# Hybrid encoder step: the recurrence unit woven over four channel tiles, parameters loaded as rows, and expert 0's tokens picked by one-hot products

### What does this kernel compute?

```python
def _rg_lru(u, h0, w_r, b_r, w_i, b_i, lam):
    r = sigmoid(einsum('bthi,hij->bthj', uh, w_r) + b_r)     # block-diagonal, 64x64
    i = sigmoid(einsum('bthi,hij->bthj', uh, w_i) + b_i)
    log_a = -RG_C * r * softplus(-lam)
    a = exp(log_a); mult = sqrt(-expm1(2.0 * log_a))
    h = _linear_scan(a, mult * i * u, h0)                    # u: causal conv of z_x, 4 taps
out_a = h * gelu(z_gate)

# experts: softmax router, best of 4 groups, top 2 of its 4 experts
for e in range(16):
    h = silu(xt @ w_gate[e]) * (xt @ w_up[e])
    y = y + combine[:, e:e + 1] * (h @ w_down[e])
```

### What does the change do?

It does six things.

1. Parameters are loaded as rows: nine DMAs from SP's queue put 60 rows of 128 words into `prow`; PE transposes them in one instruction and ACT copies them to `par`, of which `convw`, `lam` and the others are now views. POOL issues none.
2. Chunks 0 and 1 are regrouped: chunk 0 holds the four tiles of conv input, chunk 1 the four gate tiles. Chunk 0 is loaded in two halves, the row loads between them, and chunks 0 and 1 are rounded and subtracted in halves; PE waits for each half.
3. `lt`, `li`, `lq`, `lr` have two buffers, `gz` has four; `la` is gone (`ld` holds it) and the gated output stays in `lr`. `recur` is cut into `recur`, `lru_gate`, `lru_y_lo`, and all four engines get a new order by hand.
4. For expert 0, `first_of` and `onehot` (DVE) are made from the ranks, and PE multiplies `xtok` by `onehot` (40 products) straight into the banks of the transposed `xe`; `xe` is loaded from HBM from expert 1 on, after the scatter.
5. The load of `up` for expert 1 no longer waits for `xe`.
6. The ALPHA scaling moves from POOL to ACT, after `step(1)`.

The diff, cut to its core:

```diff
-        param_dmas = [
-            *[(convw[:, :, k], a["lru_conv_w"][0, k].rearrange("(j p) -> p j", p=P)) for k in range(CONV)],
...
+        def split_no(c):
+            return 2 * (c + 1) if c < 2 else c + 3
...
+            link(v.scalar_tensor_tensor(out=first_of[0:n, :], in0=lg[:, :, 0], scalar=1.0, in1=x[:, :, 0],
+                                        op0=ALU.add, op1=ALU.mult))
+            tt(onehot[0:n], iota1[0:n, :].rearrange("p (x c) -> p x c", x=1).to_broadcast([n, NT, CAP]),
+               first_of[0:n, :].rearrange("p (i x) -> p i x", x=1).to_broadcast([n, NT, CAP]),
+               ALU.is_equal).then_inc(s("chosen"), 1)
...
             load(0, 1, 1)
-            sp_.wait_ge(s("xe" + L), 16)
             load(1, 1, 1)
...
-            load_x(0)
             load_x(1)
-
-            for tiles, n in ((slice(0, NT - 1), TT), (slice(NT - 1, NT), TILES[-1][1])):
-                x = xtok[0:n, tiles, :]
-                nc.gpsimd.tensor_scalar(x, x, ALPHA, None, ALU.mult).then_inc(s("x_alpha"), 1)
             load_x(2)
...
             step(1, prev2=False)
+            act.wait_ge(s("xe" + L), 16)
+            for tiles, n in ((slice(0, NT - 1), TT), (slice(NT - 1, NT), TILES[-1][1])):
+                x = xtok[0:n, tiles, :]
+                sa.activation(x, x, ACT.Copy, scale=ALPHA).then_inc(s("x_alpha"), 1)
...
+            def xt_first():
+                pe.wait_ge(s("chosen"), 2 * l + 2)
+                for k in range(KT):
+                    for i, (t0, n) in enumerate(TILES):
+                        ins = te.matmul(ps[:, 4 + k // 4, P * (k % 4):P * (k % 4) + CAP], xtok[0:n, i, k:D:KT],
+                                        onehot[0:n, i, :], start=(i == 0), stop=(i == NT - 1))
+                ins.then_inc(s("p_xt" + L), 1)
...
-            load_chunk(0)
+            load_half(0)
+            for src_, at_, rows_ in par_rows:
+                sp_.dma_start(prow[at_:at_ + LRU_TILES * rows_, :], src_.rearrange("k (j p) -> (k j) p", p=P)
+                              ).then_inc(s("params"), 16)
+            load_half(1)
             load_chunk(1)
...
+            split_hi_half(0, 0)
+            split_hi_half(0, 1)
+            act.wait_ge(s("params"), 16 * len(par_rows) + 1)
+            sc_.activation(par[:], ps[:, 4, 0:N_PAR], ACT.Copy).then_inc(s("params"), 1)
+            split_hi_half(1, 0)
+            split_hi_half(1, 1)
...
+            conv_input(0)
+            conv_input(1)
+            gates(0)
+            conv_input(2)
+            gates(1)
+            conv_input(3)
+            split_hi(2)
+            gelu_gate(0)
+            gates(2)
+            lru_y_hi(0)
+            gelu_gate(1)
+            gates(3)
+            lru_y_hi(1)
+            gelu_gate(2)
+            gelu_gate(3)
+            split_hi(3)
...
+            head_input(0, 0)
+            lru_y_hi(2)
+            head_input(0, 1)
+            lru_y_hi(3)
+            head_input(0, 2)
+            head_input(0, 3)
...
+            conv(0)
+            conv(1)
+            recur(0)
+            conv(2)
+            recur(1)
+            conv(3)
+            lru_gate(0)
+            split_lo(2)
+            lru_y_lo(0)
+            recur(2)
+            lru_gate(1)
+            lru_y_lo(1)
+            recur(3)
+            lru_gate(2)
+            lru_gate(3)
+            split_lo(3)
+            lru_y_lo(2)
+            lru_y_lo(3)
...
+            z_tile(0, 0)
+            z_tile(0, 1)
+            lru_gates(0)
+            z_tile(0, 2)
+            lru_gates(1)
+            z_tile(0, 3)
+            z_tile(1, 0)
+            lru_gates(2)
+            z_tile(1, 1)
+            lru_gates(3)
+            z_tile(1, 2)
+            z_tile(1, 3)
```

More of the change, by code:

```diff
@@ L97, in stream_kernel @@
         e128 = small("e128", E)
+        iota1 = small("iota1", CAP)
         eps = small("eps", 2)
@@ L199, in stream_kernel @@
         nrow = small("nrow", 4)
+        first_of = small("first_of", NT)
+        onehot = small("onehot", [NT, CAP])
         taken[0] = shared_end
@@ L229, in stream_kernel @@
         chunks0 = []
[L230 to L232 removed]
+        for col in (LRU, 0):
+            chunks0.append([(w_in[:, :, col:col + 512], 0, 512)])
         Q_AT, F_AT, V_AT, G_AT = (2 * LRU + 512 * i for i in range(4))
@@ L789, in step @@
                     down(it - 1)
-            xt(0)
+            xt_first()
             step(0, prev=False)
@@ L978, in s5_split @@
         def s5_split(c, h_):
[L980 removed]
+            return 10 + 2 * c + h_ + 1
         def pairs_of(x):
@@ L1738, in _ @@
                             pattern=[[-1, P]], channel_multiplier=1).then_inc(s("pc"), 1)
-            for dst, src in param_dmas:
-                with nc.allow_non_contiguous_dma(reason="per-channel parameters, one word to a partition"):
-                    pool.dma_start(dst, src).then_inc(s("params"), 16)
             g.memset(wr[:], 0.0).then_inc(s("wz"), 1)
@@ L1897, in lru_y_hi @@
                 act.wait_ge(s("lru_y"), j + 1)
[L1898 to L1912 removed]
+                sc_.activation(yt_hi[:, j, :], lr[j % 2][:, 0:T], ACT.Copy).then_inc(s("ycat_hi"), 1)
+            conv_input(0)
[14 more added lines that the diff above has]
+            split_hi(3)
             def head_input(h, m):
@@ L1932, in _ @@
             act.wait_ge(s("pc"), 33)
-            for m in range(4):
-                head_input(0, m)
+            head_input(0, 0)
[4 more added lines that the diff above has]
+            head_input(0, 3)
             for h in range(HEADS):
@@ L2071, in recur, with lru_y_lo @@
                                 ALU.mult).then_inc(s("lru_y"), 1)
+            def lru_y_lo(j):
                 dve.wait_ge(s("ycat_hi"), j + 1)
-                v.tensor_tensor(yt_lo[:, j, :], ld[:, 0:T], yt_hi[:, j, :].bitcast(F32),
+                v.tensor_tensor(yt_lo[:, j, :], lr[j % 2][:, 0:T], yt_hi[:, j, :].bitcast(F32),
                                 ALU.subtract).then_inc(s("ycat_lo"), 1)
-            dve.wait_ge(s("params"), 16 * len(param_dmas))
-            for jp in range(LRU_TILES // 2):
-                conv(2 * jp)
-                conv(2 * jp + 1)
-                recur(2 * jp)
-                recur(2 * jp + 1)
-                split_lo(2 + jp)
+            LRU_ST = (6, 10, 14, 16)
@@ L2233, in z_tile @@
                     for k in range(KT):
+                        if c < 2 and m == 0 and half == 0 and k in (0, KT // 2):
+                            pe.wait_ge(s("lo_done"), 2 * c + k // (KT // 2) + 1)
                         cols = slice(P * m, P * m + P)
```

189 lines of the change are left out of this document (89 added, 100 removed).

### Where does the old version spend its time?

How to read it: one execution, slowest core, us unless ns; L and a number is a source line. 1 busy time by engine, 2 the same in 40 slices (tenths; PEclk the granted TensorE clock), 3 DMA queues, 4 the chain that set the end, 5 groups by cost and what they waited for, 6 DMA issues and landing times.

```text
span 1569.8 us, 17055 instructions
## 1 busy us (share of the span) xinstructions
PE 1218.7 (78%) x6691; PEld 966.6 (62%) x6691; DVE 1020.1 (65%) x1032; ACT 693.9 (44%) x617; POOL 233.1 (15%) x240
## 2 busy tenths in 40 slices
PE   3978999698079999998394462989943899999950
PEld 3878898577057777775273362967742677667630
DVE  3775545744348888885767998343460778778828
ACT  3542323302047777774223343631331677766720
POOL 4002000000330000000301972000006000000021
PEclk9988889598589999999696585999956999999975
DMA  8627210061569999996634008351026899999846
GB/s 213 230 54 33 83 59 6 4 196 60 178 234 347 380 393 402 391 387 235 152 65 83 0 1 62 108 190 54 1 108 194 301 365 385 375 370 375 345 140 152
DMA packets 82215, 302.57 MB, mean 193 GB/s; under 512 B 23656, under 2 KB 45448, under 8 KB 69544
## 3 DMA queue, kind: packets, MB, share of 16 engines
q1 hardware_dynamic: 65360, 246.04, 46.5%
q0 software_dynamic: 16800, 55.78, 11.9%
HBM read 265.80 MB, written 33.64 MB: 191 GB/s over the span
## 4 chain that ended last, share of the span: by engine, by line
PE 46%; DVE 22%; DMA 16%; ACT 6%; issue 6%; POOL 2%; SPq 1%; POOLq 0%; DVEq 0%; ACTq 0%
PE ps L2216 12%; PE ps L2217 12%; PE ps L2218 12%; DMA raw<-in_moe_w_down 6%; DVE wlo L684 4%; ACT whi L610 4%; DMA u_d<-ub 2%; DMA raw<-in_moe_w_up 2%; PE ps L1673 2%; PE ps L374 1%; POOL xg L336 1%; DMA raw<-in_moe_w_gate 1%; DMA raw<-in_w_in_ab 1%; DVE s_jtmp L1475 1%; PE ps L2319 1%
## 5 line engine op out<-in xcount | busy, mean ns | idle before, releaser
L684 DVE TENSOR_TENSOR wlo<-raw,whi 128x4096 fp32r<-128x4096 f32 x92 | 407.1, 4425 | 121.9 <-ACT whi L610 121.7
L610 ACT ACTIVATE whi<-raw 128x4096 fp32r<-128x4096 f32 x92 | 333.8, 3628 | 122.2 <-DMA raw<-in_moe_w_down 83.4
L2216 PE MATMUL ps<-whi,xet_lo 128*96 128x512 f32 x512 | 207.9, 406 | 19.6 <-ACT hx L623 15.6
L2217 PE MATMUL ps<-wlo,xet_hi 128*96 128x512 f32 x512 | 205.2, 401 | 0.0
L2218 PE MATMUL ps<-whi,xet_hi 128*96 128x512 f32 x512 | 205.0, 400 | 0.0
L2216 PE MATMUL ps<-ft_hi,wlo 128*128 128x288 f32 x384 | 121.9, 317 | 14.7 <-DVE wlo L1988 14.2
L2216 PEld LDWEIGHTS ps<-whi,xet_lo 128*96 128x96 f32 x512 | 85.6, 167 | 59.2 <-issue 24.9
L2218 PE MATMUL ps<-ft_hi,whi 128*128 128x288 f32 x384 | 118.4, 308 | 2.8 <-issue 2.8
L2217 PE MATMUL ps<-ft_lo,whi 128*128 128x288 f32 x384 | 118.8, 309 | 0.6 <-issue 0.6
L2216 PE MATMUL ps<-whi,ht_lo 128*96 128x512 f32 x256 | 105.2, 411 | 10.8 <-DVE ht_lo L698 8.7
L2218 PEld LDWEIGHTS ps<-whi,xet_hi 128*96 128x96 f32 x512 | 84.2, 164 | 37.6
(11 more groups left out here) (448 smaller groups left out, 2186.5 us busy)
## 6 DMA issues: line engine op xcount, KB each, us to landing
raw<-in_moe_w_gate SPq DMA_DIRECT2D x32, 2048.0 KB, 9.8
raw<-in_moe_w_up SPq DMA_DIRECT2D x32, 2048.0 KB, 9.9
raw<-in_moe_w_down SPq DMA_DIRECT2D x30, 2048.0 KB, 9.9
xe<-xg POOLq DMA_DIRECT2D x32, 384.0 KB, 8.7
yg<-ysb POOLq DMA_DIRECT2D x32, 384.0 KB, 6.1
raw<-in_w_in_ab SPq DMA_DIRECT2D x16, 512.0 KB, 7.5
raw<-in_w_out_s SPq DMA_DIRECT2D x4, 2048.0 KB, 8.9
xg<-zeros POOLq DMA_DIRECT2D x4, 1536.0 KB, 14.7
```

What stands on the lines that cost most here:

```text
L610: sa.activation(whi[q][:], raw[q][:], ACT.Copy).then_inc(s(f"hi{q}" + L), 1)
L684: v.tensor_tensor(wlo[q][:], raw[q][:], whi[q][:].bitcast(F32), ALU.subtract).then_inc(s(f"lo{q}" + L), 1)
L2216: te.matmul(out, l_lo, r_hi, start=first, stop=False)
L2217: te.matmul(out, l_hi, r_lo, start=False, stop=False)
```

### How fast was the old version?

| | |
|---|---|
| median of 3 runs | 1569.22 us |
| the profiled execution | 1571.28 us |
| its span, first to last instruction | 1569.8 us |
| PE busy | 1218.7 us (78%) |
| DVE busy | 1020.1 us (65%) |
| ACT busy | 693.9 us (44%) |
| POOL busy | 233.1 us (15%) |
| chain that ended last | PE 46%, DVE 22%, DMA 16%, ACT 6%, issue 6% |

### What was predicted before the run?

No single bound: PE, DVE and DMA limit successive stages. Front 27 us plus experts 9.6 gave 37 off the profiled 1571.28, so 1534.3; the median being 2.1 lower, 1532 us was forecast, range 1513 to 1554.

### Faster or slower?

Change in run time: -2.5%.

The changed kernel took 1527.68 us in the median of 4 runs (1527.47 to 1532.3), the kernel before 1569.43 beside it: a ratio of 0.9747 (95% interval 0.9717 to 0.9778). The forecast was 1532, with a range of 1513 to 1554. The span of the profiled execution fell from 1569.8 to 1525.5 us. The same kernel run again on another chip gave 0.980 (the first experiment). The experiments come from three chips, each with the kernel before beside it: the front alone, the word-wise parameters, one set of gate tiles and ALPHA back on POOL on one; the zero, ALPHA in ACT's gap, the late stores and the short pick on a second; the stores as rows, the held short pick and the two combined kernels on a third. Only the second has the changed kernel itself beside its edits.

What follows compares the result with a forecast made beforehand.

Steps and rivals of the forecast that it cites:

- Part 1: Start of the kernel: parameters as rows and half chunks let conv(0) start at 34.3 us, 13 us earlier (range 9 to 15).
- Part 2: Recurrence stage: order and buffers remove most of DVE's idle 18.5 us; `kt` ends 27 us earlier, 13 of them Part 1's.
- What follows moves as a block: After `kt`: heads, output projection and routing keep their lengths, so the front's 27 us carry through whole.
- Rival A: Near 100 to 122 us: the word stores' storm stalls ACT 13.67 us and delays `kt` to 128; 1545 us, chance 0.16.
- one of my signs of being wrong: Around the end of the recurrence stage: ACT or PE idle over 5 us near 100 to 120 us.
- Part 3: Start of each expert stage: picking expert 0's tokens on PE takes 10 to 16 us; xt(1) 9.1 us earlier, 8.6 net.
- Part 4: Start of each expert stage: scaling on ACT takes 4.6 us, so up(0,2) starts 3.8 us later (0 to 4.6) per layer.
- The sum for the experts: Both expert stages: net gain of 4.8 us per layer (range -1 to 15), 9.6 for both layers.
- Rivals B: Expert stages: scatter and reload lose 12 us instead of 6.5, scaling costs 4.6; 1543 us, chance 0.14.
- C: Expert stages: nothing is held up and the scaling hides, up to 13 us a layer; 1516 us, chance 0.08.
- E: Recurrence stage: one wait keeps the tiles serial, so only Part 1 counts; 1546 us, chance 0.03.
- D: Expert loop: ACT's 4.6 us slip puts load and rounding in series each turn; 1588 us at 2 us a turn, chance 0.03.

Runs made afterwards that it cites:

- the front alone: Changed kernel with its expert stages put back as before (expert 0 through HBM, up load waiting, ALPHA on POOL): 1550.55 us, ratio 0.987.
- the zero: The changed kernel again with nothing edited, on the second chip, as reference for the edits run beside it: 1536.52 us, ratio 0.980.
- ALPHA in ACT's gap: Changed kernel with the ALPHA scalings still on ACT, but behind the rounding of expert 0's down weights instead of ahead of silu(1): 1525.31 us, ratio 0.973.
- the late stores: Changed kernel with the eight word-wise stores of recurrence states moved in POOL's queue behind the four heads: 1540.51 us, ratio 0.9815.
- the short pick: Changed kernel with expert 0's one-hot products over the first of five token tiles only, 16 instructions instead of 80 (computation left out): 1545.41 us, ratio 0.9854.
- the held short pick: Changed kernel, products over one of five token tiles, up (expert 1) and gate (expert 2) loads held until expert 1's tokens land: 1545.62 us, ratio 0.9836.
- the two combined kernels: Changed kernel with states stored as rows and ALPHA in ACT's gap: 1516.3 us, ratio 0.9645; the same plus silu(0) before rounding expert 1's up: 1514.32, 0.9641.

### Why was the prediction right, and where it was not?

The time fell as forecast (4.3 us beside the forecast), but as a sum of steps that err both ways. By the means of the traces `slot` comes 23.8 us earlier (380.8 in seven executions, 404.6 before, in one trace) and the experts are 12.8 shorter (671.0 against 683.8), 36.6 us together; the forecast had 27 and 9.6, the same sum. Part of that is luck, as the terms show.

- **Part 1, parameters and half chunks: mis-sized.** conv(0) came 10.1 us earlier, not 13. I had the halves of chunk 0 at 13 and 16.5 us, at 319 to 370 GB/s; at 10 to 15 us the engines gave 275, ACT rounded the halves at 17.96 and 20.31, and the first product began at 22.33, not 18.5. What counts for conv(0) is chunk 1: I had it landed at 23, ACT could round it from 25.59 on, and DVE was free at 31.95 instead of 28.8. The mechanism stands: 4 to 5 us of it are the rows.
- **Part 2, the weave: right.** recur(0) to the end of `kt` was forecast as 44 to 114.8, 70.8 us, and took 70.6 (47.15 to 117.74), with 1.5 us of idle time at `yt_lo` and 2.44 for `dfac`. The missing 3 us of the front (24.0 instead of 27) are those of part 1. What I said of the buffers was loose: 5 to 6 us hang on the second set, at a place that I had not named.
- **"What follows moves as a block": wrong in detail.** `kt` came 24.0 us earlier and `slot` 27.2 on one chip, 21.1 on the other.
- **Rival A: the mechanism was there, its place was not.** ACT's late start moved with the stores (10.97 us of idle time before `hv`, of which some 6 are lateness), and did not hit `kt`. So one of my signs of being wrong, ACT idle for over 5 us near 100 to 120, came true without its price; it was badly chosen, since ACT stands 5.09 us there with rows as well. Nor is it the stores' own words that fill the engines in the window I quoted, 130 to 135 us before the change: all of its transfers but the one of instructions belong to SP's loads, which are slow behind the stores. But the storm cost PE its 1.49 and 2.27 us and a further stretch at a granted clock of 0.50 in the first head (130 to 135 us, where with rows it is 1.00). From `kt` of head 0 to that of head 1 it is 49.5 us (52.1 on the second chip) and 45.5 with rows; before the change it was 50.5, so the old kernel paid about the same and the difference did not show it. With rows instead of words `slot` comes 3 to 10 us earlier over all chips, 7 to 8 on the one chip that ran both. The rule of the Trainium skill cited there, refill mostly hidden, is not what these runs show beside word-wise stores: the transfer of the instruction queue took 8.2 us before the change, and after it PE stood until 2.2 to 2.5 us behind that transfer's late start.
- **Part 3, expert 0 on chip: sizes off, in both directions.** The picking was put at 10 to 16 us and took 19.41, 80 instructions at 0.243, with the clock at 0.50 throughout. The nearest row, a transpose of the same width at half clock, was 0.19, so the clock is only part of it; why a product costs more than a transpose at the same clock no run shows. I said that it hides behind `xe`(1). It just does not: PE reaches xt(1) without idle time, some 1.7 us after the tokens have landed (403.92 and 3.7). Only in layer 1 on the second chip did the tokens come last, with a wait of 1.05 us. Contention had been put too high: POOL's waiting for the scatter was 9.64 instead of 6.85 us, 2.8 for my 5, and the reload landed in 3.7 us, nothing for my 1.5. From `slot` to xt(1) it took 31.9 us instead of 43.7, 11.8 less, where I had 9.1. The short pick shows that this length is also a spacer that keeps a weights' load behind the reload, a coupling I had on no list.
- **Part 4, ALPHA on ACT: right to the tenth, but not weighed.** The wait was 3.84 us for the forecast 3.8, and some 1.6 more as the clock fell. The sentence that taking the scaling off POOL brings nothing was meant for the order before. In the new one it spares DVE a lengthening of 6.1 us, and still costs more than it spares: xt(3) is 2 to 4 us later a layer with ALPHA on ACT than with ALPHA on POOL. What neither the forecast nor the change saw is ACT's gap.
- **The sum for the experts: 9.6 us forecast for both layers, about 13 measured** (667.5 and 671.7 against 684.7, and 12.8 by the means above), with single stages that move by 8 to 10 us without any edit. The start of the stage agrees: xt(3) comes 5.9 and 6.6 us earlier, 12.5 in both layers. So the total was close because the experts brought 3 to 8 us more than forecast, and the front, on the second chip, 6 us less.
- **Rivals B, C and E** were not met, **D** neither: from 480 to 530 us PE is busy 50.00 of 50 and the DMA share is 1.00, as before, and from xt(3) to xt(15) the changed kernel takes 219.4 and 218.4 us in the two layers against 217.8 and 224.0.

### What carries over to other kernels?

Look for transfers of single words before anything else: 15 such loads nearly halved the rate from 10 to 15 us (153 GB/s, and 156 when they were put back, against 275), and 8 such stores of 512 words cost stalls on engines that have nothing to do with them; one transpose on PE turns either into rows. When a step moves to another engine, ask what stands beside it in the new order, and look for a gap in that engine's own program (5.15 us here, worth 5.6 us a layer) before paying for it. A gain at the start of a streamed loop counts only until the loads are the late ones, and finishing early can even let a large load slip ahead of a small one that is needed sooner.

### What did the runs show of the hardware?

- POOL's multiplications of 120x4096 and 96x1024 and DVE's subtraction of 128x4096 beside them: 15.79 and 10.53 us, against 13.36 and 4.43 apart. POOL's first took 10.61 either way; DVE's, begun in the middle of it, and POOL's second were the longer ones.
- fp32 products with 96 moving columns: 0.243 us an instruction at a granted clock of 0.50, which stayed at 0.50 for all 19.4 us although PE did nothing else.
- Behind eight stores of 512 single words a load of 512 KB took 26.7 us to land instead of 8.1. A transfer of the instruction queue started at 125.7 to 134.0 us instead of 109.0 to 110.3, and in nine of nine traces PE went on 2.2 to 2.5 us after its start. In the kernel before it took 8.2 us, where about 0.9 is usual.
- In the same storm ACT stood 10.97 us before one instruction, 12.46 in the run with one set of gate tiles, where with rows it stands 5.09; on the second chip ACT was on time and PE stood 3.00 and 2.66 us.
- A reload of 0.39 MB issued 4.9 us after a load of 2.1 MB took 8.0 us; with no such load ahead of it (the zero, on the same chip), 3.7.
